# Scores and value products of a stick-breaking attention in 64 x 64 array tiles, in another order

**Trace summary.** How to read it: one execution, slowest core, us unless ns; L and a number is a source line. 1 busy time by engine, 2 the same in 40 slices (tenths; PEclk the granted TensorE clock), 3 DMA queues, 4 the chain that set the end, 5 groups by cost and what they waited for, 6 DMA issues and landing times.

```text
span 1810.0 us, 38617 instructions; the slowest of 8 cores (1795.4 to 1810.0 us)
## 1 busy us (share of the span) xinstructions
PE 1662.2 (92%) x14006; PEld 739.9 (41%) x14192; DVE 529.7 (29%) x790; ACT 1398.6 (77%) x1681; POOL 403.0 (22%) x557
## 2 busy tenths in 40 slices
PE   3799999999999989899999999999999999999998
PEld 1344444443444334334334344344333343434445
DVE  2356666655000020223214132132023141313212
ACT  1455656544333698998999999999999999999993
POOL 2223233223443130012112021021001030213132
PEclk9899999999999888999999999999999999999999
DMA  8745555324664383365568475676426475758696
GB/s 178 229 140 156 159 158 157 102 83 82 119 117 95 99 172 118 112 166 101 161 164 172 114 166 116 160 177 147 127 82 143 116 164 149 147 147 134 159 204 116
DMA packets 264628, 253.88 MB, mean 140 GB/s; under 512 B 132896, under 2 KB 223136, under 8 KB 264320
## 3 DMA queue, kind: packets, MB, share of 16 engines
q0 software_dynamic: 138800, 94.14, 29.7%
q1 hardware_dynamic: 124928, 156.98, 29.3%
q10 hardware_dynamic: 720, 0.29, 0.1%
HBM read 241.13 MB, written 42.21 MB: 157 GB/s over the span
## 4 chain that ended last, share of the span: by engine, by line
PE 53%; ACT 27%; issue 13%; DMA 5%; DVE 1%; POOL 0%; ACTq 0%; POOLq 0%; DVEq 0%; SPq 0%
PE ps L83 23%; ACT b_LW L1441 18%; PE b_Z L1097 9%; PE b_Z L1175 6%; ACT b_LW L1434 6%; PE b_Z L1131 4%; PE b_Z L1186 3%; PE b_Z L1195 3%; DMA xs<-hT 3%; PE psr L83 1%; PE b_Z L1140 1%; PE b_Z L1102 1%; DMA out<-f_xt 1%; DMA Wk<-w_in 1%; PE lg L339 1%
## 5 line engine op out<-in xcount | busy, mean ns | idle before, releaser
L1434 ACT ACTIVATE b_LW<-b_Z 128x1024 bf16<-128x1024 f32 (+1 forms) x592 | 542.5, 984 | 36.6 <-PE b_Z L1097 19.6
L1441 ACT ACTIVATE b_LW<-b_Z 128x1024 bf16<-128x1024 f32 (+1 forms) x592 | 522.2, 975 | 14.9 <-PE b_Z L1140 14.6
L1097 PE MATMUL b_Z<-b_QT,b_KT 64*128 64x256 bf16 (+1 forms) x4736 | 414.9, 272 | 64.7 <-ACT b_LW L1434 31.7
L1097 PEld LDWEIGHTS b_Z<-b_QT,b_KT 64*128 64x128 bf16 x4736 | 161.4, 95 | 353.3 <-issue 344.1
L1140 PE MATMUL b_Z<-b_LW,b_cb 128*128 128x512 bf16 (+1 forms) x1101 | 282.5, 371 | 9.2 <-issue 6.4
L1364 DVE CAST b_CS<-b_Z 128x512 bf16<-128x512 f32 (+1 forms) x127 | 79.2, 624 | 450.7 <-PE b_Z L1131 450.7
L83 PE MATMUL ps<-xwo,wt 128*128 128x512 bf16 x877 | 196.7, 381 | 4.6 <-ACT fo L693 2.8
L1033 POOL TENSOR_TENSOR f_mg<-f_m 128x512 bf16<-128x512 f32 (+1 forms) x40 | 41.8, 1049 | 594.1 <-DVE f_m L1331 594.1
L1175 PE MATMUL b_Z<-b_LW,b_V 128*64 128x256 bf16 (+1 forms) x2296 | 155.2, 277 | 2.3 <-ACT b_LW L1441 1.9
L1140 PEld LDWEIGHTS b_Z<-b_LW,b_cb 128*128 128x128 bf16 x1184 | 92.4, 98 | 127.1 <-issue 59.6
L1366 DVE TENSOR_TENSOR b_CS<-b_Z,b_base 128x512 bf16<-128x512 f32 x152 | 104.9, 690 | 126.3 <-PE b_Z L1131 126.3
(11 more groups left out here) (107 smaller groups left out, 1432.9 us busy)
## 6 DMA issues: line engine op xcount, KB each, us to landing
b_KT<-kt_d SPq DMA_DIRECT2D x138, 512.0 KB, 4.4
b_V<-v_d SPq DMA_DIRECT2D x67, 512.0 KB, 4.9
xs<-hT SPq DMA_DIRECT2D x15, 2048.0 KB, 10.0
f_wr<-w_br POOLq DMA_DIRECT2D x37, 256.0 KB, 7.0
v_d<-vo POOLq DMA_DIRECT2D x65, 128.0 KB, 2.8
kt_d<-kto POOLq DMA_DIRECT2D x64, 128.0 KB, 2.0
g_d<-fo POOLq DMA_DIRECT2D x64, 128.0 KB, 2.1
f_wr<-w_out POOLq DMA_DIRECT2D x32, 256.0 KB, 6.7
```

Of the source, the lines that this page charges most:

```text
L1097: ins = e.matmul(z[:, c0 + lo:c0 + 256], lhsT=KT[rh * 64:(rh + 1) * 64, sl, pp * 512 + j * 128:pp * 512 + (j + 1) * 128], rhs=QT[rh * 64:( ...
L1434: e.activation(out=cols(LW[:, s % RS, x * 1024:(x + 1) * 1024], 2, half), in_=cols(first_pass_bank(x), 2, half), func=AF.Softplus).then_in ...
L1441: e.activation(out=cols(LW[:, s % RS, x * 1024:(x + 1) * 1024], 2, half), in_=cols(second_pass_banks(s)[:, x * 1024:(x + 1) * 1024], 2, ha ...
```

**Timings so far.**

- median of 3 runs: 1811.74 us (1809.7 to 1812.03)
- the profiled execution: 1811.5 us; span of its slowest core 1810.0 us
- TensorE (PE) busy, whole span: 1662.2 us (92%)
- TensorE weight loads (PEld): 739.9 us (41%)
- ScalarE (ACT) busy, whole span: 1398.6 us (77%)
- mean granted TensorE clock of that core: 0.974 of full speed

**Task.**

```python
def one_block(args):                      # 128 query rows qb at positions qp, all keys
    qb, qp = args
    z = jnp.einsum('bhqd,bhkd->bhqk', qb, k, preferred_element_type=jnp.float32) * scale
    visible = (kpos[None, :] < qp[:, None]) & key_ok[None, :]
    log_1m = jnp.where(visible, jax.nn.log_sigmoid(-z), 0.0)
    later = lax.cumsum(log_1m, axis=3, reverse=True) - log_1m
    w = jnp.where(visible, jnp.exp(jax.nn.log_sigmoid(z) + later), 0.0)
    return jnp.einsum('bhqk,bhkd->bhqd', w.astype(v.dtype), v,
                      preferred_element_type=jnp.float32)
...
branches = jnp.stack([oa * jax.nn.silu(za), ob * jax.nn.silu(zb)], axis=2)
y = jnp.einsum('blgc,gcd->blgd', branches, w_branch)
g = jax.nn.sigmoid(gates.reshape(b, lp, N_BRANCH, D_MODEL))
merged = jnp.sum(g * y, axis=2)
return x + jnp.einsum('bld,de->ble', merged, w_out)
```

**Patch.** The first pass's scores are split by keys: one matmul of 64 rows by 128 columns becomes two of 64 by 64. The value products are split by keys too: one of 128 rows by 64 columns becomes two of 64 by 64, and a step's 16 matmuls are made in two halves, each of which visits every pair of heads with one half of the keys; the second half waits (va_rdy) until the first has ended, and is followed by the first half of the next step. The schedule is new: value products are spread over all steps, between the two groups in steps without a filler, behind the second group and ahead of the fold in steps with one. The second pass's scores stay as they were.

```diff
--- before.py
+++ after.py
@@ -776,6 +776,7 @@
         st_last = T.sem("f_st_last")
         za_rdy, lp_rdy, fold_rdy, cs_rdy, base_rdy, arg_rdy, w_rdy, av_rdy, oacc_rdy, oo_rdy = (T.sem("b_" + n) for n in (
             "za_rdy", "lp_rdy", "fold_rdy", "cs_rdy", "base_rdy", "arg_rdy", "w_rdy", "av_rdy", "oacc_rdy", "oo_rdy"))
+        va_rdy = T.sem("b_va_rdy")
         bra_rdy, brb_rdy, yo_rdy, ev_rdy, mg_rdy = (T.sem("f_" + n) for n in ("bra_rdy", "brb_rdy", "yo_rdy", "ev_rdy", "mg_rdy"))
 
 
@@ -882,17 +883,16 @@
         for b in range(1, nbt):
             bt, pn = batches[b], batches[b - 1]["n"]
             n, done = bt["n"], 0
+            cut = [0]
+            for i in range(n):
+                cut.append(cut[-1] + (1 if steps[bt["s0"] + i]["half"] else 2))
             for i in range(n):
                 s = bt["s0"] + i
-                if s in slot:
-                    continue
-                ahead = 2 if s + 1 in slot and i + 1 < n else 1
-                upto = min(pn, max(-(-pn * (i + ahead) // n), i + ahead + pn - RS + 1))
-                av_mid[s] = [batches[b - 1]["s0"] + v for v in range(done, upto)]
+                upto = min(pn, max(-(-pn * cut[i + 1] // cut[n]), i + 2 + pn - RS))
+                new = [batches[b - 1]["s0"] + v for v in range(done, upto)]
+                at = 0 if s in slot else (len(new) + 1) // 2
+                av_mid[s], av_end[s] = new[:at], new[at:]
                 done = max(done, upto)
-            while done < pn:
-                av_end.setdefault(bt["s0"] + n - 1, []).append(batches[b - 1]["s0"] + done)
-                done += 1
 
         def cols(t, nb, half):
 
@@ -1094,8 +1094,17 @@
                     for rh in range(2):
                         c0 = (2 * x + rh) * 512 + pq * 256
                         lo = 128 if stp["half"] else 0
-                        ins = e.matmul(z[:, c0 + lo:c0 + 256], lhsT=KT[rh * 64:(rh + 1) * 64, sl, pp * 512 + j * 128:pp * 512 + (j + 1) * 128],
-                                       rhs=QT[rh * 64:(rh + 1) * 64, qs, pp * 256 + lo:pp * 256 + 256], start=(pq == 0), stop=True, skip_group_check=True)
+                        rows = slice(rh * 64, (rh + 1) * 64)
+                        if w == "A":
+
+                            for kh in range(2):
+                                k0 = pp * 512 + j * 128 + kh * 64
+                                ins = e.matmul(z[kh * 64:(kh + 1) * 64, c0 + lo:c0 + 256], lhsT=KT[rows, sl, k0:k0 + 64],
+                                               rhs=QT[rows, qs, pp * 256 + lo:pp * 256 + 256], start=(pq == 0), stop=True,
+                                               tile_position=(rh * 64, kh * 64), skip_group_check=True)
+                            continue
+                        ins = e.matmul(z[:, c0 + lo:c0 + 256], lhsT=KT[rows, sl, pp * 512 + j * 128:pp * 512 + (j + 1) * 128],
+                                       rhs=QT[rows, qs, pp * 256 + lo:pp * 256 + 256], start=(pq == 0), stop=True, skip_group_check=True)
                 if stp["diag"] is not None:
                     for rh in range(2):
                         c0 = (2 * x + rh) * 512
@@ -1153,29 +1162,44 @@
                                    tile_position=(32 * g, 0), skip_group_check=True)
                 return ins
 
-            def values(s):
+            def half_values(s, cfg, first):
+
+                stp = steps[s]
+                vt, j = v_of(stp["chunk"]), stp["j"]
+                lo = 128 if stp["half"] else 0
+                for q in range(2):
+                    for kh in range(2):
+                        pp = 2 * (cfg if kh == 0 else 1 - cfg) + q
+                        rows = slice(kh * 64, (kh + 1) * 64)
+                        for rh in range(2):
+                            c0 = (pp // 2) * 512 + (pp % 2) * 256
+                            w0 = (2 * (pp // 2) + rh) * 512 + (pp % 2) * 256
+                            h = 2 * pp + rh
+                            ins = e.matmul(O[rh * 64:(rh + 1) * 64, c0 + lo:c0 + 256], lhsT=vt[rows, j * 512 + h * 64:j * 512 + (h + 1) * 64],
+                                           rhs=LW[rows, s % RS, w0 + lo:w0 + 256], start=(stp["i"] == 0 and first and q == 0), stop=True,
+                                           tile_position=(kh * 64, rh * 64), skip_group_check=True)
+                return ins
+
+            def values_a(s):
                 stp = steps[s]
                 bt = batches[stp["b"]]
-                c, j = stp["chunk"], stp["j"]
-                vt = v_of(c)
+                c = stp["chunk"]
                 if stp["i"] == 0:
-
                     e.wait_ge(w_rdy, 2 * (bt["s0"] + bt["n"]))
                 if s == chunks[c]["s0"]:
                     if c < batches[-1]["c0"] + NV:
                         e.wait_ge(ld_v[c % NV], 16 * (c // NV + 1))
                     else:
                         e.wait_ge(ld_vl, 16 * (batches[-1]["c1"] - batches[-1]["c0"] - NV))
-                lo = 128 if stp["half"] else 0
-                for pp in range(4):
-                    for rh in range(2):
-                        c0 = (pp // 2) * 512 + (pp % 2) * 256
-                        w0 = (2 * (pp // 2) + rh) * 512 + (pp % 2) * 256
-                        h = 2 * pp + rh
-                        ins = e.matmul(O[rh * 64:(rh + 1) * 64, c0 + lo:c0 + 256], lhsT=vt[:, j * 512 + h * 64:j * 512 + (h + 1) * 64],
-                                       rhs=LW[:, s % RS, w0 + lo:w0 + 256], start=(stp["i"] == 0 and pp % 2 == 0), stop=True,
-                                       tile_position=(0, rh * 64), skip_group_check=True)
-                ins.then_inc(av_rdy, 1)
+                half_values(s, stp["i"] % 2, True).then_inc(va_rdy, 1)
+
+            def values_b(s):
+
+                stp = steps[s]
+                e.wait_ge(va_rdy, s + 1)
+                half_values(s, 1 - stp["i"] % 2, False).then_inc(av_rdy, 1)
+                if stp["i"] + 1 < batches[stp["b"]]["n"]:
+                    values_a(s + 1)
 
             def branch_sum(bank, wv, tl, brn, first):
 
@@ -1239,15 +1263,17 @@
                 for i in range(n):
                     s = s0 + i
                     first_pass(s, 0)
+                    if i == 0 and b:
+                        values_a(prev["s0"])
                     for v in av_mid.get(s, []):
-                        values(v)
+                        values_b(v)
                     if s in slot:
                         filler(s)
                     first_pass(s, 1)
+                    for v in av_end.get(s, []):
+                        values_b(v)
                     if i > 0:
                         fold(s - 1)
-                    for v in av_end.get(s, []):
-                        values(v)
                 last = s0 + n - 1
                 for i in range(n):
                     s = s0 + i
@@ -1284,8 +1310,9 @@
                         carry(s)
                     for x in range(2):
                         tri(s, x).then_inc(arg_rdy, 1)
+            values_a(batches[-1]["s0"])
             for s in range(batches[-1]["s0"], len(steps)):
-                values(s)
+                values_b(s)
 
             bank_of = [0, 1, 2, 3, 6, 7]
             e.wait_ge(ev_rdy, NIT)
```

**Estimate beforehand.** First passes bound by TensorE with fillers, ScalarE without: 21 us saved over 112 pairs, less bank waits and 4 us at the end, leaves about 16 us. Forecast 1796 us, 8 times in 10 between 1778 and 1828 us.

**Outcome.** Change in run time: +3.6%.

The changed kernel takes 1875.09 us (median of 4 runs, 1873.72 to 1880.44) against 1811.88 us (median of 4 runs): a ratio of 1.0355, 95% interval 1.0339 to 1.037. One of the four runs of the kernel before was in a slower state (1983.57 us); the ratio and its interval leave such runs out, and without it the median is 1811.74 us. The prediction was 1796 us, between 1778 and 1828 us, faster; the time moved the other way, and by four times as much.

The account below looks back on a forecast made before the run.

Parts of the forecast that it names:

- What bounds which batch: First passes: without fillers ScalarE bounds, 3.73 us for two steps; with fillers TensorE, 3.92 us a pair.
- Four tiles of 64 x 64 at once, and no cost between equal shapes: Filled pairs: four 64 x 64 tiles stream at once; shape changes, about 0.12 us each, fall from eight to six.
- Doubled counts cost no stream time: First-pass scores and values: if four tiles stream at once, doubled counts add no stream time; the pair needs 3.68 us.
- The pair of steps at ScalarE's 3.73 us: Batches with fillers: pair falls from 3.92 us to ScalarE's 3.73 us, 0.19 us saved, 21 us over 112 pairs.
- a rival in which doubled matmuls follow one another too slowly: First-pass pair's 64 matmuls take 10 ns more each: 4.32 us, near 1857 us; chance of slower by over 0.2% 0.25.
- gives some back by waits on ScalarE's banks: Uneven pair, its filled step holding filler and values: waits on ScalarE's banks return some of the gain; no size given.
- The end: Behind the last batch: each value step waits for its own first half, about 0.17 us, 22 times, 4 us lost.

**Why the prediction was wrong.**

The change made the kernel 63 us slower (1811.88 to 1875.09 us), where about 16 us of gain was forecast. The main cause is the doubled number of TensorE's instructions in the first passes: with each of those matmuls of the kernel before cut in two, in the old tiles and the old order, it took 1852.8 us, 43 us more. The second cause is the new order: put alone into the kernel before, it took 1841.53 us, 31 us more. The two don't add up (74 us): in the old tiles the new order brings a ninth change of array shape into a pair of steps, which the changed kernel, with six, does not have. The third is the value products behind the last batch, which cost 12 to 14 us.

In what follows a filler is a group of matmuls of the branch and output products that runs within a step of a first pass; a pair is one filled step (with a filler) and the plain step beside it (without), and there are 112 pairs. A fold is TensorE's group of matmuls that sums a step's softplus values.

**What bounds which batch: right.** Batches without fillers hang on ScalarE, those with fillers on TensorE, as the prediction read it. After the change ScalarE still runs 14 softplus in 13.08 us without fillers. One size was read a little high: 12 softplus in 11.18 us, 0.932 us each, include the time by which the last one outlasts its turn. The starts lie 0.90 to 0.92 us apart, which makes 3.63 us for the four of two steps and not 3.73 us. The forecast would have been some 6 us faster still.

**Four tiles of 64 x 64 at once, and no cost between equal shapes: right.** Eight score matmuls of 256 columns take 0.41 us from first start to last end, four of the old ones took 0.39 to 0.40 us; a step's sixteen value matmuls take 0.61 to 0.63 us, as eight of the old did (0.63 us). The values' weight loads start 0.14 us after the scores' with no gap, where the old starts lay 0.33 us apart, about 0.12 us of them lost on the change of shape. By the Trainium skill, page "TensorEngine Tiling (Array Packing)", section "Key Properties", a change of tiling mode drains TensorE and tiles work independently; by these gaps, the trace agrees.

**"Doubled counts cost no stream time": true, and it decided nothing.** The step took it that what streams as fast costs as much, and put the doubled instructions at nothing. The instructions themselves ran out: TensorE stood still 12 times for 0.9 to 3.5 us, 21.7 us in all on core 0, seven times in the middle of a group, where the program waits for nothing; the kernel before has no such stall. The trace shows what ended them: all 12 end 1.2 to 1.9 us after the end of a 16 KB packet on the instruction queue, and so do 98 of the 101 on the eight cores. On this queue 122 packets went before and 161 after the change. The stalls hang on the number of instructions (cutting the matmuls of the kernel before in two brought nine on core 0) and on the DMA load: with the fillers' loads cut, the changed kernel took 1851.39 us, 24 us less, and four stalls were left, while the kernel before stayed where it was under the same cut (1809.01 us). So TensorE stood still for instructions that came late, and fewer came late when the other loads were cut. Where a packet waited before it started, no trace shows. The pair shows the cost: its mean lies 0.31 us over its median, against 0.03 us before.

The Trainium skill, page "Runtime: NRT & Kernel Launch", section "Instruction fetch mechanics", says that an engine fetches its instructions in blocks of 16 KiB over a DMA queue of its own while it runs, and that this is mostly hidden. The trace agrees on the blocks (0.64 MB in 39 packets), and by count on the rest: on core 0, 74 of them came in the changed kernel's filled first passes, 44 in those of the kernel before, and 11 of the 74 went with one of the 12 stalls. These 11 took 20.8 us, more than the whole gain that was forecast. The prediction named a rival in which doubled matmuls follow one another too slowly, 10 ns each, near 1857 us: its sign was right, its mechanism not, as within a group they follow as fast as assumed.

**The pair of steps at ScalarE's 3.73 us: wrong.** It is 4.12 us in the median. The prediction knew of an uneven pair that "gives some back by waits on ScalarE's banks", and put no number on it; that term was larger than the gain. The filled step now holds a filler and a step's values. Its values and fold stand between its second group and the plain step's first group, so those scores come late, ScalarE takes them late, and the next filled step's scores wait for ScalarE to free the banks: 0.33 us later than usual. The loop is 0.37 us from the filled step's first scores to its filler, 0.97 us to its second scores, 0.78 us to the fold behind the values, 0.33 us to the plain step's first scores, and 1.66 us from those to the next filled step's, of which ScalarE's read is about 1 us: 4.11 us. The old order put back into the changed kernel doesn't help (1876.99 us, pair 4.11 us): two steps' values in a row wait for their own half sums, 0.40 us of idle time between their weight loads, and that eats the two saved changes. 4.12 - 3.92 = 0.20 us over 112 pairs is 22 us.

**The end: the right term, half its size or less.** Behind the last batch each step's second half of products waits for its first half, put at 0.17 us a step, 4 us in all. The trace has 0.79 us for a step where 0.43 us stood, 0.36 us more, 8 us in all: 0.20 us in which the last matmuls run out beyond their stream, and 0.16 us of idle time behind them. With the old products at the end alone, the changed kernel took 1860.72 us, 12 to 14 us less.

Together: as a mean of the eight cores the first passes grew by 47 us and the stretch behind them by 10 us, 57 us in all; the slowest core's time grew by 63 us. Of the 47 us, 22 us are the longer pair (core 0's median), and about 22 us a core are the stalls of 0.9 us and more (173 us on the eight cores).

**What to carry over.**

Count instructions as well as streamed columns: where TensorE needs twice as many in the same time and DMA is busy, look for idle times put down to "issue" in the middle of a group, and for packets of the instruction queue that end just before TensorE goes on. Where TensorE and another engine hand two buffers back and forth, an order is priced by the longest loop through both engines, not by the sum on one. Where a sum is split over row tiles that meet in one PSUM region and its second half is made to wait for the first, other work has to stand between the halves: here the bare wait made a step of 0.43 us take 0.79 us.

**What was not expected of the hardware.**

The granted clock fell behind a row of stalls: core 2 stood still for 1.1, 2.0 and 2.1 us within 17 us, at a granted clock of 1.00, and from 1677 us on it was 0.57 over 4 us, near the lower of its two levels, 1.2 of 2.4 GHz. Whether the stalls made it fall wasn't tried. The changed kernel by windows (busy us by engine, granted clock, DMA share, GB/s):

```profile
1668.00:1673.60 5.60, 5.25 (x119) 3.43 (x119) 2.60 (x4) 4.08 (x5) 1.62 (x3) 1.00 1.12 194
1673.60:1676.00 2.40, 0.26 (x15) 0.03 (x4) 0.16 (x1) 0.83 (x1) 1.59 (x2) 1.00 1.03 138
...
1677.00:1681.00 4.00, 4.00 (x56) 2.35 (x56) 1.38 (x3) 2.40 (x3) 1.18 (x2) 0.57 0.67 72
1681.00:1686.00 5.00, 4.74 (x112) 3.02 (x100) 2.57 (x4) 4.62 (x5) 2.47 (x4) 1.00 0.98 174
```

A filler's four matmuls of 256 columns took up to 1.06 us there and 0.60 us at full clock. And the DMA share around the last of these stalls was 1.12 and 1.03 of the sixteen engines, and TensorE did 0.26 us of matmuls in 2.40 us while data moved at 138 GB/s.
